# Seven places for u rows and five for v rows, instead of six and six

**Profile.** The page is one execution under the profiler, slowest core; times in us unless marked ns, Lnnn a source line. Parts: engine busy times, 40 slices in busy tenths (PEclk is TensorE's granted clock), DMA queues, the critical chain, the costliest instruction groups (busy, mean ns, idle before and its releaser), DMA issues.

```text
span 885.1 us, 7698 instructions; the slowest of 8 cores (859.6 to 885.1 us)
## 1 busy us (share of the span) xinstructions
PE 590.0 (67%) x2634; PEld 315.2 (36%) x2634; DVE 503.0 (57%) x1324; ACT 98.7 (11%) x215; POOL 373.4 (42%) x415
## 2 busy tenths in 40 slices
PE   4999998649999877786666756765326467213234
PEld 3997965625555434332222322221003133100000
DVE  1799434839653675647674577644745321664344
ACT  1331221020100010000100001000100121110000
POOL 3000000425566555656564665565654100266550
PEclk9999997757788899989897999787558567755555
DMA  8997346768899999999999999999998998199994
GB/s 224 348 336 248 123 144 191 192 237 279 299 324 328 328 331 327 316 323 333 325 320 326 299 337 319 332 325 332 319 329 326 321 337 320 51 320 331 318 341 163
DMA packets 64614, 257.17 MB, mean 291 GB/s; under 512 B 7312, under 2 KB 7456, under 8 KB 58560
## 3 DMA queue, kind: packets, MB, share of 16 engines
q0 software_dynamic: 55648, 202.02, 69.2%
q1 hardware_dynamic: 8928, 54.66, 18.5%
HBM read 256.52 MB, written 0.13 MB: 290 GB/s over the span
## 4 chain that ended last, share of the span: by engine, by line
DMA 33%; PE 30%; DVE 12%; POOL 11%; issue 9%; another core or an unknown queue 3%; ACT 2%; SPq 1%; POOLq 0%; DVEq 0%
DMA u_rows<-u_dram,expert 19%; DMA v_rows<-v_dram,expert 12%; PE ps L716 11%; POOL u_rows L373 6%; POOL v_rows L373 5%; PE ps L418 3%; PE ps L431 3%; PE ps L665 2%; DMA raw<-stream_dram 2%; DVE tmp L1064 2%; DVE u_rows L1319 2%; PE ps L483 1%; PE ps L720 1%; PE ps L612 1%
## 5 line engine op out<-in xcount | busy, mean ns | idle before, releaser
L1319 DVE SCALAR_TENSOR_TENSOR u_rows<-u_rows,ps 128x1024 f32<-128x1024 f32 x192 | 232.7, 1220 | 227.8 <-DMA u_rows<-u_dram,expert 166.6
L716 PE MATMUL ps<-v_rows,weight 128*128 128x512 f32 x512 | 283.9, 710 | 98.8 <-DVE weight L1332 50.1
L373 POOL DMA_INDIRECT u_rows<-u_dram,expert x192 | 182.4, 950 | 226.2 <-DVE expert L1296 152.5
L373 POOL DMA_INDIRECT v_rows<-v_dram,expert x192 | 181.5, 945 | 190.1 <-PE ps L716 91.0
L716 PEld LDWEIGHTS ps<-v_rows,weight 128*128 128x128 f32 x512 | 111.1, 226 | 264.5 <-issue 176.5
L720 PE MATMUL ps<-v_rows,weight 128*32 128x256 f32 x512 | 63.5, 602 | 135.5 <-DVE weight L1332 80.2
L720 PEld LDWEIGHTS ps<-v_rows,weight 128*32 128x32 f32 x512 | 14.1, 137 | 184.2 <-DMA v_rows<-v_dram,expert 108.9
L939 ACT ACTIVATE gelu<-dot 128x2 f32<-128x2 f32 x96 | 19.3, 203 | 476.3 <-DVE u_rows L1319 343.9
L418 PE MATMUL ps<-xT_t,raw 128*128 128x160 f32 (+1 forms) x288 | 42.9, 309 | 0.0
L418 PEld LDWEIGHTS ps<-xT_t,raw 128*128 128x128 f32 x288 | 41.1, 190 | 1.2 <-issue 0.2
L1332 DVE TENSOR_SCALAR weight<-ident,gelu,gate 128x128 f32<-128x128 f32 x128 | 39.7, 361 | 1.8 <-ACT gelu L939 1.8
(11 more groups left out here) (283 smaller groups left out, 581.8 us busy)
## 6 DMA issues: line engine op xcount, KB each, us to landing
raw<-stream_dram SPq DMA_DIRECT2D x45, 1024.0 KB, 16.9
u_rows<-u_dram,expert POOLq DMA_INDIRECT x192
v_rows<-v_dram,expert POOLq DMA_INDIRECT x192
ln_par<-ln_dram SPq DMA_DIRECT2D x4, 512.0 KB, 11.7
keys_t<-keys_dram SPq DMA_DIRECT2D x2, 1024.0 KB, 16.2
xT_t<-xT_dram SPq DMA_DIRECT2D x4, 256.0 KB, 8.3
raw<-stream_dram SPq DMA_DIRECT2D x2, 512.0 KB, 10.5
ln_par_b<-ln_b_dram SPq DMA_DIRECT2D x4, 256.0 KB, 13.6
```

The lines of the kernel that those rows point to most:

```text
L373: pool.indirect_dma_start(to[:, n % ROWS, :], None, table, bass.IndirectOffsetOnAxis(ap=B.expert[:, u, k:k + 1], axis=0)).then_inc(arrived ...
L716: last = pe.matmul(acc[:, f], B.weight[:, n % ROWS, :], row[:, f], start=first, stop=end, skip_group_check=True)
L1319: dve.scalar_tensor_tensor(r, r, 1.0, h, ALU.mult, ALU.mult, accum_out=B.dot[:, u, k:k + 1]).then_inc(dots, 1)
```

**Old kernel.**

| what | before |
|---|---|
| median of 3 runs | 889.97 us (884.56 to 894.86) |
| profiled execution | 886.79 us, slowest core's span 885.1 us |
| spans of the 8 cores | 859.6 to 885.1 us |
| TensorE busy | 590.0 us (67%) |
| VectorE busy | 503.0 us (57%) |
| GpSimd busy | 373.4 us (42%) |
| software DMA queue (the row gathers) | 202.02 MB, 69.2% of the 16 engines' span |
| GpSimd idle before issues of u rows | 226.2 us, 152.5 of them for the choice of experts |
| GpSimd idle before issues of v rows | 190.1 us, 91.0 of them for the v matmuls |

**Reference program.**

```python
def _peer(h, w_pq, sub_keys, u_tab, v_tab):
    q = (xf @ w_pq).astype(F32).reshape(T, PEER_HEADS, 2, PEER_HALF)
    s = jnp.einsum('thcd,hckd->thck', q, sub_keys.astype(F32))
    ...                      # top 16 of each half, then top 16 of the 256 sums: idx, gate
    def block(args):
        xb, ib, gb = args
        a = jnp.einsum('td,thkd->thk', xb.astype(F32), u_tab[ib].astype(F32))
        w = gb * jax.nn.gelu(a, approximate=False)
        return jnp.einsum('thk,thkd->td', w, v_tab[ib].astype(F32))
```

**Change tried.** The ring for u rows gets seven places instead of six, the ring for v rows five instead of six, and so does the ring of weights, which goes with v. Row places, semaphores and waits follow the new numbers; the order of issue and all sizes of transfers and instructions stay.

```diff
--- before.py
+++ after.py
@@ -85,7 +85,7 @@
 DELTA_BANKS = ((3, 7, 6, 4), (5, 0, 1, 2))
 O_BANKS, LATE_BANK = (7, 6), 4
 TURN_BANKS, TURN_LATE = (2, 3), 1
-ROWS = 6
+U_ROWS, V_ROWS = 7, 5
 MASK_UNIT = 4
 
 CHOICE = {2: ("keys", 0), 3: ("keys", 1), 5: ("pairs", 0), 6: ("pairs", 1), 8: ("experts", 0), 10: ("experts", 1)}
@@ -180,8 +180,8 @@
              ("ang", [P, 2, HALF], F32), ("rnd", [P, 2, HALF], F32), ("red", [P, 2, HALF], F32),
              ("ones", [P, P], F32)],
 
-            [("hT", [P, DC, WIN], F32), ("keys_t", [P, NHC, NKEYS], F32), ("u_rows", [P, ROWS, D], F32),
-             [[("v_rows", [P, ROWS, D], F32)],
+            [("hT", [P, DC, WIN], F32), ("keys_t", [P, NHC, NKEYS], F32), ("u_rows", [P, U_ROWS, D], F32),
+             [[("v_rows", [P, V_ROWS, D], F32)],
               [("kT2", [P, KVH, WIN], F32), ("logit", [P, KVH, WIN], F32), ("prob", [P, KVH, WIN], F32)]], ("sc", [P, 5, 4, NKEYS], F32), ("cut", [P, 4, NKEYS], F32),
              ("val", [P, 4, TOPK], F32), ("ix_u", [P, 4, TOPK], U32), ("ix", [P, 4, TOPK], F32),
              [[("cand", [P, 2, TOPK * TOPK], F32)], [("pT_b", [P, KVH, P], F32)]],
@@ -190,7 +190,7 @@
              ("j_f", [P, 2, SLOTS], F32), ("pick", [P, SLOTS, TOPK], F32), ("picked", [P, SLOTS, TOPK], F32),
              ("key_sel", [P, 2, SLOTS], F32), ("gate", [P, UNITS, SLOTS], F32), ("gsum", [P, 2], F32),
              ("expert", [P, UNITS, SLOTS], I32), ("dot", [P, UNITS, SLOTS], F32),
-             ("gelu", [P, UNITS, SLOTS], F32), ("weight", [P, ROWS, P], F32), ("kv_a", [P, 2 * KV], F32),
+             ("gelu", [P, UNITS, SLOTS], F32), ("weight", [P, V_ROWS, P], F32), ("kv_a", [P, 2 * KV], F32),
              ("rt", [P, 4, KVH, HALF], F32), ("rmax", [P, KVH], F32), ("nmax", [P, KVH], F32),
              ("rsum", [P, KVH], F32), ("sexp", [P, KVH], F32)],
         )
@@ -212,8 +212,8 @@
         acc_1, hps_1 = ps[:, 2, :], banks(0)
 
         w_in = [sem(f"w_in{i}") for i in range(RING)]
-        u_in = [sem(f"u_in{i}") for i in range(ROWS)]
-        v_in = [sem(f"v_in{i}") for i in range(ROWS)]
+        u_in = [sem(f"u_in{i}") for i in range(U_ROWS)]
+        v_in = [sem(f"v_in{i}") for i in range(V_ROWS)]
         unit_done = sem("unit_done")
         xT_hi_set, xT_lo_set, w_hi_set, w_lo_set = (
             sem("xT_hi_set"), sem("xT_lo_set"), sem("w_hi_set"), sem("w_lo_set"))
@@ -368,12 +368,12 @@
             pool.wait_ge(unit_done, U_I + 4)
             pool.memset(B.att[:], 0.0).then_inc(att_clear, 1)
 
-            def rows(table, to, arrived, u, k):
+            def rows(table, to, arrived, places, u, k):
                 n = part(u, k)
                 pool.indirect_dma_start(
-                    to[:, n % ROWS, :], None, table,
+                    to[:, n % places, :], None, table,
                     bass.IndirectOffsetOnAxis(ap=B.expert[:, u, k:k + 1], axis=0)).then_inc(
-                    arrived[n % ROWS], 16)
+                    arrived[n % places], 16)
 
             def gather_up(layer, g):
                 u, first = divmod(g * GROUP, SLOTS)
@@ -382,19 +382,19 @@
                     pool.wait_ge(expert_ready, 2 * u + first // TOPK + 1)
                 for k in range(first, first + GROUP):
                     n = part(u, k)
-                    if n >= ROWS:
-
-                        pool.wait_ge(dots, n - ROWS + 1)
-                    rows(tables_u[layer], B.u_rows, u_in, u, k)
+                    if n >= U_ROWS:
+
+                        pool.wait_ge(dots, n - U_ROWS + 1)
+                    rows(tables_u[layer], B.u_rows, u_in, U_ROWS, u, k)
 
             def gather_down(layer, g):
                 u, first = divmod(g * GROUP, SLOTS)
                 for k in range(first, first + GROUP):
                     n = part(u, k)
-                    if n >= ROWS:
-
-                        pool.wait_ge(v_used, n - ROWS + 1)
-                    rows(tables_v[layer], B.v_rows, v_in, u, k)
+                    if n >= V_ROWS:
+
+                        pool.wait_ge(v_used, n - V_ROWS + 1)
+                    rows(tables_v[layer], B.v_rows, v_in, V_ROWS, u, k)
 
             for layer, (g0, g1) in enumerate(((0, 5 * NG), (5 * NG, 6 * NG))):
                 gather_up(layer, g0)
@@ -706,18 +706,18 @@
             def add_row(u, k, acc):
 
                 n = part(u, k)
-                pe.wait_ge(v_in[n % ROWS], 16 * (n // ROWS + 1))
+                pe.wait_ge(v_in[n % V_ROWS], 16 * (n // V_ROWS + 1))
                 pe.wait_ge(weights, n + 1)
                 first, end = k == 0 and u in (0, 4, 5), k == SLOTS - 1 and u in (3, 4, 5)
-                row = B.v_rows[:, n % ROWS, :]
+                row = B.v_rows[:, n % V_ROWS, :]
                 if u < A_UNITS:
                     for half in range(2):
                         f = slice(half * 512, (half + 1) * 512)
-                        last = pe.matmul(acc[:, f], B.weight[:, n % ROWS, :], row[:, f], start=first, stop=end,
+                        last = pe.matmul(acc[:, f], B.weight[:, n % V_ROWS, :], row[:, f], start=first, stop=end,
                                          skip_group_check=True)
                 else:
                     for j in range(PARTS):
-                        last = pe.matmul(acc[j * OWN:(j + 1) * OWN, 0:QUART], B.weight[:, n % ROWS, 0:OWN],
+                        last = pe.matmul(acc[j * OWN:(j + 1) * OWN, 0:QUART], B.weight[:, n % V_ROWS, 0:OWN],
                                          row[:, j * QUART:(j + 1) * QUART], start=first, stop=end,
                                          skip_group_check=True)
                 last.then_inc(v_used, 1)
@@ -1314,8 +1314,8 @@
                 u, first = divmod(g * GROUP, SLOTS)
                 for k in range(first, first + GROUP):
                     n = part(u, k)
-                    dve.wait_ge(u_in[n % ROWS], 16 * (n // ROWS + 1))
-                    r = B.u_rows[:, n % ROWS, :]
+                    dve.wait_ge(u_in[n % U_ROWS], 16 * (n // U_ROWS + 1))
+                    r = B.u_rows[:, n % U_ROWS, :]
                     dve.scalar_tensor_tensor(r, r, 1.0, h, ALU.mult, ALU.mult,
                                              accum_out=B.dot[:, u, k:k + 1]).then_inc(dots, 1)
 
@@ -1326,10 +1326,10 @@
                 dve.wait_ge(gelus, g + 1)
                 for k in range(first, first + GROUP):
                     n = part(u, k)
-                    if n >= ROWS:
-
-                        dve.wait_ge(v_used, n - ROWS + 1)
-                    dve.tensor_scalar(B.weight[:, n % ROWS, 0:width], eye[:], B.gelu[:, u, k:k + 1],
+                    if n >= V_ROWS:
+
+                        dve.wait_ge(v_used, n - V_ROWS + 1)
+                    dve.tensor_scalar(B.weight[:, n % V_ROWS, 0:width], eye[:], B.gelu[:, u, k:k + 1],
                                       B.gate[:, u, k:k + 1], ALU.mult, ALU.mult).then_inc(weights, 1)
 
             def rope(rows, n_rows, heads, blk):
```

**Forecast.** The prediction took the DMA transfers of the expert rows as the bound, so only a queue running dry costs time. It added 0 for the steady part and 3 us for start and norm or second layer to 890, giving 893 us, range 883 to 908.

**After the run.** Run time went up by 1.0%.

The kernel with seven u places and five v places takes 900.37 us (median of 4; 892.8 to 905.91) against 892.41 us (884.56 to 895.3) of the kernel before: ratio 1.0101, interval 1.0059 to 1.0142. It is slower by 8 us by the medians and by 9 by the ratio, about 1%. (Some executions of any of these kernels run slower, with one die's cores at a lower granted clock; the ratios leave them out, and of a profile only cores of an undisturbed die are used.) The profiled execution's slowest core spans 891.1 us, the eight cores 873.7 to 891.1.

What follows compares the result with a forecast made beforehand.

Steps and rivals of the forecast that it cites:

- within 1%: Whole kernel: the time changes by no more than 1%, around 893 us; chance 0.60.
- slower: Whole kernel: slower, most strongly by losing a row's time in every eighth pair, 19 us, giving 909 us; chance 0.33.
- The sum of the prediction: Whole kernel: 3 us added to 890 us, giving 893 us, no change beyond 1%.
- the bound: Expert rows: transfers set the pace, 16 DMA engines busy 0.99 of the time; only a queue running dry costs anything.
- the seventh u place does nothing: GpSimd's row issue: a waiting v issue holds back the u rows behind it, so the seventh place can hardly be filled.
- the delay of about 4 us: Expert rows: a pair's second v row waits for half of the next pair, until 421.4, about 4 us later.
- nothing booked in the steady part: Steady expert rows: 0 us, as eight or nine rows stay queued, over 12 us of DMA work.
- start and norm: Layer start: 1.6 us for one row fewer ahead; about as much again in the second layer or after the norm.

**Why the prediction was right on the outcome and booked too little.**

The time of 900.4 us lies in the range that was given, 883 to 908, and the effect is small, as forecast. The ratio of 1.0101 falls on the border between "within 1%" (given 0.60) and "slower" (0.33), so which of the two it became was chance. The sum of the prediction, 3 us, is a third of the 9 us measured.

**Main cause.** The lost v place makes GpSimd issue v rows later and, since it issues in one fixed order, the u rows behind them as well; with less issued ahead, some of the 16 DMA engines now and then find nothing to do. With five v places and everything else as before, addresses included, the kernel took 1.0085 of the time before (1.0051 to 1.0118); the whole change took 1.0101; with seven u places and six v places it took 1.0021, which its interval (0.9989 to 1.0054) does not tell from no change. A u row was issued 16.4 us before its product, and is issued 12.2 us before it in the changed kernel (medians, mean of eight cores).

**Right: the bound.** The prediction said that the transfers set the pace of the expert rows, with the DMA engines busy 0.99 of the time, and that only a queue that runs dry can cost anything. The bytes are the same after (202.02 MB of rows), and no engine's busy time rose by 1% or more. From 250 to 580 us the DMA share was 0.986 to 0.990 in the profiles with six v places in use in this stretch and 0.978 to 0.983 in those with five, which is 1 to 4 us of 330.

**Right: the seventh u place does nothing.** The prediction read it from GpSimd's waits: 91.0 us for TensorE to free v places against 24.3 us for VectorE, 13.8 of these in a single wait. After, the wait for u places is 4.6 us and nothing got faster. With seven u places and six v places it fell as well, from 24.6 to 10.1 us (mean of eight cores), and the wait for the v matmuls rose from 117.1 to 141.4 us: a free u place only moved GpSimd's waiting to the v rows.

**Right: the delay of about 4 us.** The prediction took it from the timeline: the second v row of a pair waits for the first use of the next pair, 4 us later. Measured: 4.2 us less from the issue of a u row to its product. In the changed kernel's timeline the second v row of a pair waits 2.86 us for such a use.

**Wrong: nothing booked in the steady part.** The prediction argued that eight or nine rows stay queued, over 12 us of work, more than any step between pairs. The number of rows was nearly right: 12.0 to 12.4 us from issue to landing, at 3.1 us a step, are about four u rows and four v rows. The work behind it was not. Of the packets of issued rows, those that no engine has started yet are only 3.7 rows' worth on average (4.8 before), about 6 us, and less than three rows' worth in 23% of the time (9% before; counted from the end of GpSimd's issue, 250 to 580 us, mean of eight cores). The rest has moved already, though its rows have not landed, because the engines stand at different rows. The trace's semaphore records show it: a row's landing is signalled in sixteen parts, and from the first of them to the last it takes 5.8 and 6.1 us on average on the two cores of the changed kernel where all are recorded (6.1 and 9.9 us on two cores before), while a row takes 1.6 us to move. So the engines ahead can run dry while rows are still "in flight"; which engine is ahead the records do not show. The Trainium skill, "DMA: Bandwidth & Descriptors", section "Why a DMA increments its semaphore by 16 and not by 1", states that only the full count of sixteen means that all the data has landed; the spread of the sixteen signals agrees with it. The price of the step: with the wait for v places as if there were five, only in steps 32 to 143, the kernel took 1.0040 (1.0018 to 1.0062), 3.5 us where 0 had been booked. This is the slowest core's time; the mean core's span grew by 0.9 us (-0.9 to 2.8), so the price is less sure than the idle DMA time is.

**Right place, too small: start and norm.** The prediction booked 1.6 us, one row's time, at the layer's start and about as much again at the norm or in the second layer, 3 us in all. With that wait only in the first 32 steps and from step 144 on, the kernel took 1.0059 (1.0032 to 1.0086), 5.2 us. How it divides is open. At the norm TensorE is kept from v rows by the norm and the turning of the hidden state, and the rows 281 to 310 of the layer's 320 arrive within 51.8 us in the changed kernel and 47.8 in the one before (mean of eight cores); the last ten rows win most of it back in this pair, so that 1.2 us remain, and 3.5 in the pair of kernels with the shorter wait inside and outside the middle. At the start the profiles give 1.1 to 1.5 us, no more than two kernels alike there differ. The second layer cost nothing: its rows to the end took 115.4 us with the five-place wait and 115.7 with six places (mean of eight cores).

So the sum was 3 us where some 9 were measured: by the two kernels with the shorter wait in a part of the steps, 3.5 of the missing 6 in the middle and about 2 at start and norm, each of the two give or take 2.

**Not shown.** In the one pair of profiles of before and after, the mean 4 KB packet of a row took 197.8 and 200.3 ns in the first layer, which is worth 6.6 of the 8.3 us between them. So this pair by itself shows the shorter head start, but not what it costs; the cost rests on the runs. In profiles from one chip the packet's time did not follow the places (202.8 ns with seven and six, 202.5 with seven and five in the other order), so it is taken for a difference of the executions or chips, not for an effect of the change; that this pair ran on the same chip is not known.

**The fall-off is not steep.** With eight u and four v places the kernel took 1.0109 (1.0063 to 1.0156), hardly more than with seven and five, though the landing time fell to 10.3 us and the packets not yet started to 3.3 rows' worth (four cores). One thing seen beside it: the sixteen signals of a row then come closer together, 4.8 us on the one core where all are recorded, so the engines stand nearer to each other. That this is why the loss stays small is not tested. Nor is it shown how much of the loss comes through u rows held back by v rows ahead of them: with v rows issued one pair later behind u rows, seven and five still took 1.0077 (1.0045 to 1.0109), but there the head start stayed at 12.8 us, and the last v matmul of the layer came 15.7 us behind the last v issue instead of 10.7.

**What to carry to other kernels.**

When two rings are fed by one in-order issuer, the ring whose wait ends last sets the head start of both: here, taking a place from it cost u rows and v rows 4 us of head start alike, and a place added to the other was worth nothing that could be measured. A DMA share of 0.99 with many transfers in flight is not a reserve of so many transfers' time: here eight rows not yet landed were less than four rows of packets not yet started. Count those before you book zero. Do not price a ring by the issuer's total wait, which here moved one way on one core and the other way on another; compare the time from issue to use. Price the interruptions of the consumer too, and look at whether it takes pairs: here five places were, in head start, nearer to four than to six.

**What the runs showed of the hardware.**

- The shortest landing of a 512 KB gather of 128 rows in the views above is 4.1 us after its issue, of which GpSimd's instruction takes 0.94. The Trainium skill, "DMA: Bandwidth & Descriptors", section "Anatomy of one DMA — SWDGE (gpsimd) path", gives 2.0 us plus the bytes over 436 GB/s. By that page the estimate is 3.2 us; the traces' 4.1 to 4.5 us, the shortest of each view, are longer, and the measurement decides.
- A quarter less head start (16.9 us with seven and six places, 12.4 with six and five) moved the DMA share from 250 to 580 us only from 0.990 to 0.978, and a further 2 us (10.3 with eight and four) by nothing that the views show (0.978 again; means of the four cores of one die).
- The sixteen landing signals of one 512 KB gather are spread over several us, mostly more with more gathers queued (means, 250 to 580 us, cores where all signals are recorded): on core 2 over 9.9 us with six v places and 6.1 with five, in another pair of kernels, on core 3, over 9.7 and 5.9, and over 4.8 with eight and four (core 1). Cores differ: core 0 of the kernel before has 6.1.
- Among cores of one kernel the first v matmul comes 15.0 us after the first row issue on some and up to 31.9 us on others (kernel before), with the same instructions; the stretch of 180 to 200 us of a single core says little about a change.
